# How the recurrence of a hybrid layer turns its rows: whole-array transposes for two chunks instead of 64x64 products for one

## The chip, the core and the metric

The kernel runs on one core of one Trainium2 chip. The time is device microseconds of one execution, and the number for a kernel is the median of its runs. TensorE (PE), ScalarE (ACT), VectorE (DVE) and GpSimd (POOL) each work through their own queue in order; SyncE (SP) starts DMAs. An instruction that waits on a semaphore holds up everything behind it on its engine.

## What is computed

Two blocks of a model run over 512 tokens of width 1024, the first with 256 context tokens ahead of them. The part in question is the mixer of the first layer, an RWKV-7 recurrence with 16 heads of 64, in both directions:

```python
def wkv7_scan(s0, r, w, kk, a, k, v):
    def step(s, inp):
        r_t, w_t, kk_t, a_t, k_t, v_t = inp
        s_kk = jnp.einsum('bhvk,bhk->bhv', s, kk_t)
        s = (s * w_t[:, :, None, :] - s_kk[..., None] * (kk_t * a_t)[:, :, None, :]
             + v_t[..., None] * k_t[:, :, None, :])
        return s, jnp.einsum('bhvk,bhk->bhv', s, r_t)
...
for d in range(2):
    flip = flip_time if d == 1 else identity
    yc, s_ctx = wkv7_scan(zero_state, *rwkv7_dir_inputs(cx, d, flip))
    yl, _ = wkv7_scan(s_ctx, *rwkv7_dir_inputs(lat, d, flip))
```

The rest (projections, a dense and an expert feed-forward layer, a pooling layer, the second block with two attentions) surrounds it and is not touched.

## The kernel before

`Kernel.pairs` computes the recurrence in chunks of 64 tokens: the 768 tokens are 12 chunks, the first four of them context, and both directions go together (`d` 0 and 1; `chunk_at(n, d)` is where step n of a direction lies, so that one walks up and the other down). Two heads share the 128 partitions, which makes eight pairs `p`. Partitions hold a head's 64 features, columns hold tokens.

For every chunk `n` there are steps of two kinds. The front depends on no other chunk: `score` (products of the scaled keys and removal vectors, FK from `sb_Pi`, FB from `sb_sg`, with FA and FR from `sb_ex_and_FR`), a mask product on VectorE (L1534), a diagonal and a first turned block on GpSimd (L1156, L1159), `first` on VectorE (L1538), `trans` (below), and then five levels of `X` and `T` that invert a triangular matrix: a product X on TensorE (L1299), its mask on VectorE (L1544), a product T on TensorE (L1311), its copy on ScalarE (L1450), and `turn` on VectorE (L1541). The chain carries the state from chunk to chunk: `W`, `U`, `Y`, `Z` (L1318 to L1356), each with a copy on ScalarE (L1454, L1458, L1467), and the state's product on VectorE (L1550).

`trans` turns the three operands of a chunk whose tokens have to be on partitions: the keys FK, the values `v` and the removal vectors FB. Each is multiplied, as 64x64 weights of one head, by the identity, so that a chunk costs 2 directions x 3 operands x 2 heads = 12 products into bank 4 of PSUM. One ScalarE instruction (L1446) copies all of it, 384 columns on 128 partitions, into `TR`, a part of the weight ring (`w_ring`). The next chunk's `trans` waits for that copy.

Features of a pair (`main` in the code: decay, in-context rate, normalised key, and so on; names begin with the engine: P, A, D, G) are computed while the pair before goes through its chunks. Their end is: `Pg` and `Ag` (gate product and its copy, L1199, L1399), GpSimd's products `kka`, `A`, `B`, then `kd0` and `kd1` on ScalarE (L1390), `kdk`, `K`, `R`, `kds`, `coefin` on GpSimd (L1099, L1102, L1108, L1111, L1114). The pair's first score waits for `K`.

The order on every engine comes out of one list. `quad(g)` writes down the front of four chunks and, between it, the chain of the four before; the features and the outputs of the pair before are then spread evenly over that list, by their index (`due`). So a front step that is added or taken away shifts where each feature stands. `rec` steps of a pair make three quads.

## Time and profile before

| | us |
|---|---|
| median of 3 runs | 3118.28 |
| the runs | 3116.97 to 3122.32 |
| the profiled execution, own time | 3119.06 |
| its span, first to last instruction | 3117.5 |
| TensorE busy in it | 2903.6 (93%) |
| VectorE busy | 1898.1 (61%) |
| ScalarE busy | 1391.4 (45%) |
| GpSimd busy | 527.2 (17%) |
| mean granted clock of TensorE | 0.978 |

The recurrence takes the stretch from about 325 to 1020 us. The busy shares are means over the whole program; what limits a stretch is seen from who waits there and for whom. The waits are put down to the releaser that came last. A TensorE product of float32 with 64x64 operands shows as two records, so the counts of records are twice those of the code; "x4" in a row merges neighbours of the same form. Matmuls overlap, so that a row's length is not the distance to the next.

### The profile page before, as it was taken

The numbers are of one execution on the slowest core, as the hardware profiler recorded it, in microseconds if no ns is written. First come the engines' busy times: TensorE is split into PE (matmuls) and PEld (weight loads), VectorE is DVE, ScalarE is ACT, GpSimd is POOL, SyncE is SP. The second block draws the span as 40 slices with busy tenths as digits, with TensorE's granted clock in tenths as the row PEclk, the third lists the DMA queues.
The fourth block names the chain that finished last, engine by engine and source line by source line (L and its number), as shares of the span: only waits on it lengthen the run. The fifth ranks groups of instructions, "written<-read, shape, count | busy, mean of one in ns | idle before, by whom it ended". The sixth has DMA issues, their size and how long they took to land. (4 is left out here: it accounts for less than half of the span.)

```text
span 3117.5 us, 66953 instructions
## 1 busy us (share of the span) xinstructions
PE 2903.6 (93%) x28881; PEld 2394.8 (77%) x28881; DVE 1898.1 (61%) x3015; ACT 1391.4 (45%) x2069; POOL 527.2 (17%) x482
## 2 busy tenths in 40 slices
PE   7899899999999889999989999999989977999999
PEld 2795788888878658887659999999965744668877
DVE  4841555556555347765667888888875156466652
ACT  1212445545544342221336777777744346333331
POOL 1001545555443010000001000000010035100000
PEclk9999999999999999999989999999999998999999
DMA  5553000000000266655328999999942210122222
GB/s 204 186 197 123 7 20 21 21 21 21 21 3 4 82 231 255 268 200 195 119 95 371 382 367 368 373 366 367 367 160 90 100 36 19 67 97 95 95 93 83
DMA packets 73859, 482.38 MB, mean 155 GB/s; under 512 B 11107, under 2 KB 13027, under 8 KB 32144
## 3 DMA queue, kind: packets, MB, share of 16 engines
q1 hardware_dynamic: 59360, 418.48, 35.6%
q0 software_dynamic: 11952, 51.91, 4.5%
q10 hardware_dynamic: 2304, 8.39, 0.7%
q8 instruction: 197, 3.23, 0.4%
q14 instruction: 46, 0.38, 0.0%
HBM read 457.20 MB, written 34.13 MB: 158 GB/s over the span
## 5 line engine op out<-in xcount | busy, mean ns | idle before, releaser
L2313 DVE TENSOR_TENSOR sb_moe_w_lo<-w_ring,sb_moe_w_hi 128x1408 fp32r<-128x1408 f32 (+1 forms) x132 | 255.3, 1934 | 71.6 <-ACT sb_moe_w_hi L2258 70.2
L2167 PE MATMUL ps<-sb_moe_w_hi,sb_x_feat_lo 128*128 128x352 f32 x832 | 273.4, 329 | 7.7 <-DVE sb_moe_w_lo L2313 7.6
L2169 PE MATMUL ps<-sb_moe_w_hi,sb_x_feat_hi 128*128 128x352 f32 x832 | 267.6, 322 | 0.0
L2168 PE MATMUL ps<-sb_moe_w_lo,sb_x_feat_hi 128*128 128x352 f32 x832 | 266.9, 321 | 0.0
L2258 ACT ACTIVATE sb_moe_w_hi<-w_ring 128x2816 fp32r<-128x2816 f32 x80 | 204.4, 2555 | 14.1 <-DMA w_ring<-w_moe_up 13.3
L1450 ACT ACTIVATE sb_tb<-ps 128x128 f32<-128x128 f32 x480 | 118.8, 277 | 117.1 <-PE ps L1311 116.9
L2167 PEld LDWEIGHTS ps<-sb_moe_w_hi,sb_x_feat_lo 128*128 128x128 f32 x832 | 156.2, 188 | 14.7 <-issue 14.4
L2167 PE MATMUL ps<-sb_moe_w_hi,sb_hid_feat_lo 128*128 128x256 f32 x572 | 163.2, 285 | 3.9 <-DVE sb_hid_feat_lo L2442 3.9
L2169 PE MATMUL ps<-sb_moe_w_hi,sb_hid_feat_hi 128*128 128x256 f32 x572 | 161.8, 283 | 0.0
L2168 PE MATMUL ps<-sb_moe_w_lo,sb_hid_feat_hi 128*128 128x256 f32 x572 | 161.8, 283 | 0.0
L1299 PE MATMUL ps<-sb_tb,w_ring 64*64 64x64 f32 x3840 | 146.4, 221 | 11.4 <-DVE sb_tb L1538 5.6
L2168 PEld LDWEIGHTS ps<-sb_moe_w_lo,sb_x_feat_hi 128*128 128x128 f32 x832 | 156.9, 189 | 0.0
L2169 PEld LDWEIGHTS ps<-sb_moe_w_hi,sb_x_feat_hi 128*128 128x128 f32 x832 | 156.2, 188 | 0.0
L1299 PEld LDWEIGHTS ps<-sb_tb,w_ring 64*64 64x64 f32 x3840 | 128.5, 136 | 33.5 <-DVE sb_tb L1538 15.2
L1541 DVE STREAM_TRANSPOSE sb_tb<-sb_tb 128x128 f32<-128x128 f32 x384 | 103.5, 298 | 83.3 <-ACT sb_tb L1450 82.2
L239 PE MATMUL ps<-sb_ffn_features,sb_hi_ffn 128*128 128x512 f32 x352 | 140.4, 399 | 6.8 <-DVE sb_ffn_features L388 4.2
L239 PE MATMUL ps<-sb_conv_hl,sb_hi_conv 128*128 128x512 f32 x352 | 140.3, 399 | 4.0 <-DVE sb_conv_hl L388 3.9
L241 PE MATMUL ps<-sb_conv_hh,sb_hi_conv 128*128 128x512 f32 x352 | 140.3, 399 | 0.0
L240 PE MATMUL ps<-sb_conv_hh,sb_lo_conv 128*128 128x512 f32 x352 | 138.6, 394 | 0.0
L241 PE MATMUL ps<-sb_ffn_features,sb_hi_ffn 128*128 128x512 f32 x352 | 137.8, 391 | 0.0
L240 PE MATMUL ps<-sb_ffn_features,sb_lo_ffn 128*128 128x512 f32 x352 | 137.7, 391 | 0.0
L1544 DVE TENSOR_TENSOR sb_xs<-ps,sb_mask_level 128x128 f32<-128x128 f32 x480 | 113.3, 272 | 39.8 <-PE ps L1299 38.7
(536 smaller groups left out, 7933.7 us busy)
## 6 DMA issues: line engine op xcount, KB each, us to landing
w_ring<-w_moe_up SPq DMA_DIRECT2D x67, 1408.0 KB, 8.6
sb_hm<-w_ada SPq DMA_DIRECT2D x48, 1024.0 KB, 7.0
w_ring<-w_ffn SPq DMA_DIRECT2D x22, 1024.0 KB, 4.9
w_ring<-w_up SPq DMA_DIRECT2D x22, 1024.0 KB, 4.8
sb_b_again<-w_moe_up SPq DMA_DIRECT2D x13, 1408.0 KB, 8.9
sb_hm<-w_moe_up SPq DMA_DIRECT2D x13, 1408.0 KB, 8.4
sb_t_again<-w_moe_up SPq DMA_DIRECT2D x13, 1408.0 KB, 8.2
w_ring<-w_moe_down SPq DMA_DIRECT2D x13, 1408.0 KB, 7.2
```

Source lines behind the costliest of these rows:

```text
L239: pe.matmul(out, w_hi[:, at:at + P], lo(k), start=(k == 0), stop=False)
L240: pe.matmul(out, w_lo[:, at:at + P], hi(k), start=False, stop=False)
L241: last = pe.matmul(out, w_hi[:, at:at + P], hi(k), start=False, stop=(k == KT - 1))
L1299: last = pe.matmul(ps[hh, i, d * CH:(d + 1) * CH], M[hh, d, 0, :], tb[hh, d, 0, :], start=True, stop=True)
L1450: S.activation(TB[:, s, i, :, int(lev == LAST), :], ps[:, i, 256:384].rearrange("p (d n) -> p d n", d=2), ACT.Copy).then_inc(*act_f.did("t ...
L1541: V.transpose(TB[:, s, i, :, 1, :], TB[:, s, i, :, 0, :]).then_inc(*dve_f.did(x))
L1544: V.tensor_tensor(Xs[:, i], ps[:, i, 0:P].rearrange("p (d n) -> p d n", d=2), mL[:, lev + 1, :, :], ALU.mult).then_inc(*dve_f.did("x" + x[ ...
L2167: pe.matmul(out, x_lo, w_hi, start=first, stop=False)
L2168: pe.matmul(out, x_hi, w_lo, start=False, stop=False)
L2169: return pe.matmul(out, x_hi, w_hi, start=False, stop=end)
L2258: S.activation(WH[:, s, :], raw[r], ACT.Copy).then_inc(rounded[s], 1)
L2313: return V.tensor_tensor(WL[:, s, w], raw[raw_at(c, i)[0]][:, w], WH[:, s, w].bitcast(F32), ALU.subtract)
```

## The change

- The keys and removal vectors are turned by `pe.transpose` of the whole 128x128 array: both heads and two neighbouring chunks in one instruction, in each direction. Four of them serve two chunks, and only the even step `trans` remains in the list.
- In PSUM the tokens of the first chunk are now on partitions 0 to 63 and those of the second on 64 to 127, with the heads side by side. ScalarE copies that in four instructions of 64 partitions and 256 columns each (L1470 of the new file), so that the rows land where the chain's products want them. The two directions walk the two chunks in opposite order, hence `i ^ d`.
- The values are turned once per pair, not once per chunk and direction: a new feature step `Pv` with six transposes into banks 6 and 7, and `Av` with four copies of 64 partitions and 384 columns into `VT` (L1212 and L1423 of the new file), both behind the copy of the gate and ahead of `GB` and the two scalings `kd`. TensorE's `v` waits for ScalarE's `g`, the next pair's `w0` for `v`, and W of the first chunk for `v`.
- Y no longer waits for the copies of the coming `trans`, and SyncE's loads and ScalarE's `w0` wait for other steps than the last `trans`.

```diff
-                "Ag", "GB", "Akd0", "Akd1", "Ark", "Gkdk", "GK", "GR", "Gkds", "Gcoefin"]
+                "Ag", "Pv", "Av", "GB", "Akd0", "Akd1", "Ark", "Gkdk", "GK", "GR", "Gkds", "Gcoefin"]
...
-                out += [(p, f"trans{n}") for n in cur[i:i + 1]]
+                out += [(p, f"trans{n}") for n in cur[i:i + 1 - i % 2]]
...
-            TR = ring.all[:, 8 * 512:16 * 512].rearrange("p (s i d o n) -> p s i d o n", s=2, i=4, d=2, o=4)
+            TR = ring.all[:, 8 * 512:12 * 512].rearrange("p (s i d o n) -> p s i d o n", s=2, i=4, d=2, o=2)
+            VT = ring.all[:, 12 * 512:12 * 512 + 2 * TOK].rearrange("p (u c n) -> p u c n", u=2, c=NCH)
...
+            def turned(tokens, h):
+
+                return ps[tokens, 4, :].rearrange("p (o h n) -> p o h n", o=4, h=2)[:, :, h, :]
...
-                        sp.wait_ge(pe_f.sem, pe_f.at(f"trans{NCH - 1}", p - 2))
+                        sp.wait_ge(f_pe.sem, f_pe.at("v", p - 2))
...
+                        if x == "v":
+                            pe.wait_ge(s_v[u], 16 * (p // 2 + 1))
+                            act("g")
+                            if p >= 2:
+                                pe.wait_ge(o_act.sem, o_act.at("root", p - 2))
+                            for c in range(NCH // 2):
+                                last = pe.transpose(ps[:, 6 + c // 3, c % 3 * P:(c % 3 + 1) * P], V2[:, u, c * P:(c + 1) * P],
+                                                    self.con("id"))
+                            return last
...
-                        M, tr, tb, x2 = LK[:, s, i], TR[:, s, i], TB[:, s, i], Xs[:, i]
-                        FA, FB, FK, FR, v = EX[:, p % 3], SG[:, u], PI[:, u], FR2[:, u], V2[:, u, :]
+                        M, tr, tb, x2 = LK[:, s, i], [TR[:, s, i ^ d, d] for d in range(2)], TB[:, s, i], Xs[:, i]
+                        FA, FB, FK, FR = EX[:, p % 3], SG[:, u], PI[:, u], FR2[:, u]
...
-                            if n == 0:
-                                pe.wait_ge(s_v[u], 16 * (p // 2 + 1))
                             if n:
-                                pe.wait_ge(act_f.sem, act_f.at(f"tr{n - 1}", p))
+                                pe.wait_ge(act_f.sem, act_f.at(f"tr{n - 2}", p))
                             elif p:
-                                pe.wait_ge(act_f.sem, act_f.at(f"tr{NCH - 1}", p - 1))
+                                pe.wait_ge(act_f.sem, act_f.at(f"tr{NCH - 2}", p - 1))
                             if n == 0 and p:
                                 pe.wait_ge(act_c.sem, act_c.at(f"Y{7}", p - 1))
                             if n == 4 and p:
                                 pe.wait_ge(act_c.sem, act_c.at(f"Y{NCH - 1}", p - 1))
                             for d in range(2):
-                                for o, src in ((1, FK[:, d, at(d)]), (2, v[:, at(d)]), (3, FB[:, d, at(d)])):
-                                    for hh in heads:
-                                        to = 256 * d + o * CH
-                                        last = pe.matmul(ps[hh, 4, to:to + CH], src[hh], ident[hh, hh], start=True, stop=True)
+                                first = min(chunk_at(n, d), chunk_at(n + 1, d))
+                                for o, w in enumerate((FK, FB)):
+                                    to = (2 * d + o) * P
+                                    last = pe.transpose(ps[:, 4, to:to + P], w[:, d, first:first + P], ident)
...
+                            else:
+                                pe.wait_ge(f_act.sem, f_act.at("v", p))
...
-                                    last = pe.matmul(ps[hh, 5, to:to + CH], M[hh, d, 2, :], tr[hh, d, 2, :], start=True, stop=(n == 0))
+                                    last = pe.matmul(ps[hh, 5, to:to + CH], M[hh, d, 2, :], VT[hh, u, chunk_at(n, d) // CH, :], start=True, stop=(n == 0))
...
-                            if n < 8:
-                                pe.wait_ge(act_f.sem, act_f.at(f"tr{(n | 3) + 4}", p))
-                            elif p + 1 < N:
-                                pe.wait_ge(act_f.sem, act_f.at(f"tr{(n | 3) - 8}", p + 1))
...
+                        if x == "v":
+                            pe("v")
+                            if p >= 2:
+                                act.wait_ge(pe_c.sem, pe_c.at(f"Y{NCH - 1}", p - 2))
+                            for parity, tokens in enumerate(heads):
+                                for side, hh in enumerate(heads):
+                                    last = S.activation(
+                                        VT[hh, u, :, :].rearrange("p (g c q) n -> p g c q n", g=2, c=3, q=2)[:, :, :, parity, :],
+                                        ps[tokens, 6:8, 0:3 * P].rearrange("p g (c h n) -> p g c h n", c=3, h=2)[:, :, :, side, :],
+                                        ACT.Copy)
+                            return last
...
-                            S.activation(TR[:, s, i, :, 1:4, :], ps[:, 4, :].rearrange("p (d o n) -> p d o n", d=2, o=4)[:, :, 1:4, :],
-                                         ACT.Copy).then_inc(*act_f.did(f"tr{n}"))
+                            for b, tokens in enumerate(heads):
+                                for h, hh in enumerate(heads):
+                                    last = S.activation(TR[hh, s, i + b].rearrange("p d o n -> p (d o) n"), turned(tokens, h), ACT.Copy)
+                            last.then_inc(*act_f.did(f"tr{n}"))
```

The head of the second quad on TensorE, in pair 3, from the third chunk's score on (`sb_sg` and `sb_Pi` are the operands FB and FK, `sb_ysum` that of the output's mean). Before:

```order
L1275 MATMUL ps<-sb_ex_and_FR,sb_sg 64x128 x2
L1275 MATMUL ps<-sb_ex_and_FR,sb_Pi 64x128 x2
L1328 MATMUL ps<-sb_ws,sb_tb 64x64 x4
L1291 MATMUL ps<-sb_consts,sb_Pi 64x64 x2
L1291 MATMUL ps<-sb_consts,sb_v 64x64 x2
L1291 MATMUL ps<-sb_consts,sb_sg 64x64 x2
L1291 MATMUL ps<-sb_consts,sb_Pi 64x64 x2
L1291 MATMUL ps<-sb_consts,sb_v 64x64 x2
L1291 MATMUL ps<-sb_consts,sb_sg 64x64 x2
L1214 MATMUL ps<-sb_ysum,sb_consts 128x512
L1299 MATMUL ps<-sb_tb,w_ring 64x64 x16
```

After, from the last chunk's score on:

```order
L1290 MATMUL ps<-sb_ex_and_FR,sb_sg 64x128 x2
L1290 MATMUL ps<-sb_ex_and_FR,sb_Pi 64x128 x2
L1290 MATMUL ps<-sb_ex_and_FR,sb_sg 64x128 x2
L1290 MATMUL ps<-sb_ex_and_FR,sb_Pi 64x128 x2
L1343 MATMUL ps<-sb_ws,sb_tb 64x64 x4
L1229 MATMUL ps<-sb_ysum,sb_consts 128x512
L1312 MATMUL ps<-sb_tb,w_ring 64x64 x16
```

Between U (L1328, now L1343) and the first X product (L1299, now L1312) only the mean's product stands, where six pairs of small products preceded it.

ScalarE in the third quad of pair 2, around the copy of the gate (`sb_g`) and the two scalings (`sb_a`). Before:

```order
L1454 ACTIVATE sb_ws<-ps 128x128
L1458 ACTIVATE sb_Us<-ps 128x128
L1450 ACTIVATE sb_tb<-ps 128x2x64 x3
L1399 ACTIVATE sb_g<-ps 128x512
L1450 ACTIVATE sb_tb<-ps 128x2x64
L1467 ACTIVATE sb_Y<-ps 128x2x64
L1390 ACTIVATE sb_a<-sb_a,sb_omka,sb_params 128x768
L1454 ACTIVATE sb_ws<-ps 128x128
L1450 ACTIVATE sb_tb<-ps 128x2x64
L1390 ACTIVATE sb_a<-sb_a,sb_omka,sb_params 128x768
```

After:

```order
L1478 ACTIVATE sb_ws<-ps 128x128
L1482 ACTIVATE sb_Us<-ps 128x128
L1410 ACTIVATE sb_g<-ps 128x512
L1474 ACTIVATE sb_tb<-ps 128x2x64 x4
L1423 ACTIVATE w_ring<-ps 64x6x64 x4
L1491 ACTIVATE sb_Y<-ps 128x2x64
L1401 ACTIVATE sb_a<-sb_a,sb_omka,sb_params 128x768
L1478 ACTIVATE sb_ws<-ps 128x128
L1474 ACTIVATE sb_tb<-ps 128x2x64 x2
L1401 ACTIVATE sb_a<-sb_a,sb_omka,sb_params 128x768
```

The copy of the gate moved ahead of the T copies, the four copies of the values stand in front of Y's, and the second scaling follows two T copies, not one.

VectorE at the end of the second quad of pair 2, around the normalised key (`sb_kk`). Before:

```order
L1541 STREAM_TRANSPOSE sb_tb<-sb_tb 128x2x64 x3
L1544 TENSOR_TENSOR sb_xs<-ps,sb_mask_level 128x128
L1541 STREAM_TRANSPOSE sb_tb<-sb_tb 128x2x64
L1544 TENSOR_TENSOR sb_xs<-ps,sb_mask_level 128x128 x3
L1492 SCALAR_TENSOR_TENSOR sb_kk<-sb_kk,sb_kq 128x768
L1550 TENSOR_TENSOR sb_Z<-ps,sb_pend 128x128
L1534 TENSOR_TENSOR w_ring<-ps,sb_mask_score 128x512 x4
```

After:

```order
L1565 STREAM_TRANSPOSE sb_tb<-sb_tb 128x2x64 x3
L1568 TENSOR_TENSOR sb_xs<-ps,sb_mask_level 128x128
L1565 STREAM_TRANSPOSE sb_tb<-sb_tb 128x2x64
L1568 TENSOR_TENSOR sb_xs<-ps,sb_mask_level 128x128 x2
L1516 SCALAR_TENSOR_TENSOR sb_kk<-sb_kk,sb_kq 128x768
L1568 TENSOR_TENSOR sb_xs<-ps,sb_mask_level 128x128
L1574 TENSOR_TENSOR sb_Z<-ps,sb_pend 128x128
L1558 TENSOR_TENSOR w_ring<-ps,sb_mask_score 128x512 x4
```

The normalised key's product moved ahead of the fourth mask product (`sb_xs`).

## Rows read from the trace of the kernel before

**Rows 1.** Busy time by stretch, one quad each. Columns: stretch, length, busy PE, PEld, DVE, ACT, POOL, clock, DMA share, GB/s.

```profile
591.56:625.26 33.70, 30.01 (x700) 24.38 (x696) 16.54 (x54) 15.92 (x42) 10.82 (x14) 1.00 0.01 3
...
625.26:651.40 26.14, 24.23 (x664) 21.90 (x662) 21.20 (x59) 12.59 (x38) 9.23 (x13) 1.00 0.01 3
...
651.40:680.99 29.59, 28.64 (x860) 26.98 (x857) 13.63 (x50) 17.30 (x51) 25.53 (x17) 1.00 0.16 51
```

**Rows 2.** Groups by line in the recurrence. Columns: form and count, busy us, mean ns, idle before.

```profile
L1291 PE MATMUL ps<-sb_consts,sb_Pi 64*64 64x64 f32 x768 | 56.1, 221 | 1.1
...
L1446 ACT ACTIVATE w_ring<-ps 128x384 f32<-128x384 f32 x96 | 47.0, 490 | 81.4 <-PE ps L1291 81.4
```

**Rows 3.** In order of time, expert stage: start us, us, engine, line, operands.

```profile
1664.46 0.60 PE L2162 MATMUL ps<-sb_consts,sb_hid_rows 128*128 128x128 f32 x4
...
1683.16 1.04 PE L2156 MATMUL ps<-sb_consts,sb_x_in 128*128 128x128 f32 x8
...
2284.48 0.39 ACT L2306 ACTIVATE sb_y_rows_out<-ps 128x256 f32<-128x256 f32 x1 [0.99 <-PE ps L2169]
...
2284.76 2.56 ACT L2258 ACTIVATE sb_moe_w_hi<-sb_t_again 128x2816 fp32r<-128x2816 f32 x1
```

**Rows 4.** In order of time, head of the first quad of pair 3.

```profile
586.67 2.35 POOL L1108 TENSOR_TENSOR sb_ex_and_FR<-sb_cs,sb_r 128x1024 f32<-128x1024 f32 x1
...
591.56 0.46 POOL L1156 TENSOR_TENSOR w_ring<-w_ring,sb_id_twice 128x128 f32<-128x128 f32 x1
...
595.80 0.45 PE L1299 MATMUL ps<-sb_tb,w_ring 64*64 64x64 f32 x8 [0.29 <-DVE sb_tb L1538]
...
596.18 1.56 PE L1173 MATMUL ps<-sb_tw,sb_w_pair 128*128 128x384 f32 x4
```

**Rows 5.** In order of time, head of the second quad of pair 3.

```profile
624.27 0.28 PE L1291 MATMUL ps<-sb_consts,sb_Pi 64*64 64x64 f32 x4
...
624.97 0.39 PE L1275 MATMUL ps<-sb_ex_and_FR,sb_sg 64*64 64x128 f32 x4
...
629.23 0.40 PE L1328 MATMUL ps<-sb_ws,sb_tb 64*64 64x64 f32 x8
...
629.44 0.69 DVE L1534 TENSOR_TENSOR w_ring<-ps,sb_mask_score 128x512 f32<-128x512 f32 x1 [0.88 <-PE ps L1275]
...
630.05 0.94 DVE L1489 RECIPROCAL sb_kk<-sb_kk 128x128 f32<-128x128 f32 x1
...
631.31 1.15 PE L1299 MATMUL ps<-sb_tb,w_ring 64*64 64x64 f32 x32
```

**Rows 6.** In order of time, end of the second and head of the third quad, pair 2.

```profile
558.17 0.65 DVE L1544 TENSOR_TENSOR sb_xs<-ps,sb_mask_level 128x128 f32<-128x128 f32 x3
...
558.75 1.16 DVE L1492 SCALAR_TENSOR_TENSOR sb_kk<-sb_kk,sb_kq 128x768 f32<-128x768 f32 x1
...
567.48 0.91 PE L1299 MATMUL ps<-sb_tb,w_ring 64*64 64x64 f32 x24
```

**Rows 7.** Third quad of pair 2 in order of time, then GpSimd's waits in the recurrence.

```profile
573.32 0.28 ACT L1458 ACTIVATE sb_Us<-ps 128x128 f32<-128x128 f32 x1 [0.55 <-PE ps L1328]
...
575.40 0.59 ACT L1399 ACTIVATE sb_g<-ps 128x512 f32<-128x512 f32 x1
...
578.66 1.02 ACT L1390 ACTIVATE sb_a<-sb_a,sb_omka,sb_params 128x768 f32<-128x768 f32 x1
...
579.76 3.44 POOL L1099 TENSOR_TENSOR sb_a<-sb_a,sb_k 128x1536 f32<-128x1536 f32 x1 [1.26 <-ACT sb_a L1390]
...
POOL sb_a L1099 <- ACT sb_a L1390: 8.1, 7, 1.7
```

**Rows 8.** In order of time, before pair 0.

```profile
314.61 1.94 ACT L1390 ACTIVATE sb_a<-sb_a,sb_omka,sb_params 128x768 f32<-128x768 f32 x2
...
318.12 3.42 POOL L1099 TENSOR_TENSOR sb_a<-sb_a,sb_k 128x1536 f32<-128x1536 f32 x1
```

**Rows 9.** Busy time by stretch, a low clock in pair 5.

```profile
782.00:786.00 4.00, 4.00 (x67) 3.19 (x65) 1.23 (x5) 1.35 (x3) 0.00 (x0) 0.57 0.00 0
```

More of the change, by code:

```diff
@@ L1333, in _ @@
                                 for hh in heads:
[L1334 removed]
+                                    pe.matmul(ps[hh, 5, to:to + CH], tr[d][hh, 0, :], VT[hh, u, chunk_at(n, d) // CH, :], start=True, stop=False)
                                 if n:
@@ L1370, in feature @@
                             if x == "w0" and p >= 2:
-                                act.wait_ge(pe_f.sem, pe_f.at(f"trans{NCH - 1}", p - 2))
+                                act.wait_ge(pe_f.sem, pe_f.at(f"score{NCH - 1}", p - 2))
                             if x == "a0" and p:
```

11 lines of the change are left out of this document (5 added, 6 removed).

## The prediction

> **What bounds the kernel now.** I read the table by stretches first. The recurrence over eight pairs of heads runs in quads of four chunks, and a steady pair takes 33.70 + 26.14 + 29.59 = 89.4 us. The three stretches of [rows 1] are its quads. TensorE is busy for 30.0 of 33.7, 24.2 of 26.1 and 28.6 of 29.6 us, so a saving on TensorE looks like a saving of time. The groups by line then give the object of the change: each of three operands is turned by 768 TensorE records, at eight a chunk [rows 2]. Last I read the instructions in order of time at the head of each quad, to see who is late once TensorE is quicker. There the answer changes. In the first quad GpSimd is late, in the second and third the mask, diagonal and first-turn steps, and in the third GpSimd waits on ScalarE in addition.
>
> **The turning itself.** A chunk's twelve small products (24 records) take 624.97 - 624.27 = 0.70 us [rows 5], or 1.40 us for two chunks. A 128x128 transpose is in the trace in another stage: eight take 1.04 us and four 0.60 us, so one adds 0.11 us [rows 3]. Four give 0.44 us. A full-array instruction behind 64x64 ones starts later than their pace allows: eight records at 0.70/24 each need 0.23 us, yet the next group starts 0.38 us on [rows 4], 0.15 us lost. Leaving again I put at 0.10 us, an estimate between nothing and the loss on entry. So a group of four costs 0.44 to 0.74 us; I take 0.69 us. TensorE saves about 0.7 us for two chunks, 4.3 us a pair, and pays 0.66 + 0.25 = 0.9 us for the six transposes of the values.
> The Trainium skill, page "TensorEngine Tiling (Array Packing)", Key Properties, says that a change of tiling mode drains TensorE. The trace's 0.15 us agrees with it, and over 48 groups of rows and 8 of values it speaks against this change by some 14 us of TensorE's time, which the 0.69 and 0.9 us hold already.
>
> **ScalarE's copies.** A copy of 384 columns takes 0.49 us [rows 2], and one of 256 takes 0.39 us with the next instruction 0.28 us after its start [rows 3]. No row has 64 partitions. Between half of 0.28 (if partitions counted) and 0.39 us, I take 0.28, since the row's columns are the same. Four copies take about 1.2 us where two took 0.98. The second group of transposes now waits for them, but score, W and score lie between. Those are long enough: from 624.97 to 629.23 [rows 5] there are three scores, W and two turnings, so a score takes (4.26 - 1.40 - 0.24)/3 = 0.87 us, and the two scores alone give 1.7 us for 0.2 us of signal and 1.2 us of copies. The values' four copies of 384 columns take 4 x 0.385 = 1.5 us (the overlap of [rows 3] taken from 0.49) and stand ahead of the two scalings at L1390.
>
> **Edits that cost nothing.** W, Z and Y read the values from another place, with as many products as before. Y's wait for the next quad's rows is dropped; its copy of U, for which it waits anyway, comes later on ScalarE than theirs. SyncE's loads for the pair after next wait for the values' transposes instead of the last turning, which is earlier, and for the bonus of the pair as before: at most 51 GB/s run there [rows 1], and nobody waits for them.
>
> **First quad of a pair: nothing gained.** GpSimd finishes the last score operand at 586.67 and its own next steps at 591.56, and only then begins the diagonal steps of four chunks, back to back. TensorE's fourth X product waits for them until 595.80 [rows 4]. Everything the cheaper turning saves before 595.80 becomes waiting. This quad moves only with GpSimd.
>
> **Second quad: 0.7 us gained, then 0.8 us lost.** TensorE reaches the last score sooner by 2.10 - 1.38 = 0.7 us. The fourth turning, 0.70 us, is gone too, but it lay under the chain mask product 629.44, reciprocal 630.05, first turn, X product 631.31 [rows 5], which takes as long as before. So 0.7 us. At the end of this quad the order on VectorE moves. Before, the three last level-4 mask products run at 558.17 and the 1.16 us product of L1492 behind them [rows 6]. After, it stands ahead of the fourth, so the fourth T product is late by 1.16 us less the 0.4 us that TensorE spends on the others: 0.8 us, between nil and 1.16.
>
> **Third quad: 0.7 us gained, 1.7 us lost.** Again 0.7 us at the scores, and the first X product, at 567.48 [rows 6], stands behind the same chain without the reciprocal. Later the new steps stand in the way. TensorE's transposes of the values wait for ScalarE's copy of the gate, which is queued behind the copy of U: 0.2 us for the signal (the mask product of the last score starts 0.21 us after TensorE goes on to U, [rows 5]), 0.28 and then 0.59 us [rows 7], some 1.05 us after U, with only two T products (0.46 us) between: 0.6 us idle. Then 0.9 us of transposes. The second scaling at L1390 moves behind one more T product, 0.2 us. It began at 578.66, and GpSimd, which needs it at 579.76, stood idle for it for 1.26 us; that wait is in all seven transitions, 8.1 us in all [rows 7]. So 0.6 + 0.9 + 0.2 = 1.7 us pass on one for one to GpSimd's last operand, to 591.56 and to 595.80, the bound of the next pair. The values' copies themselves stay inside this, as ScalarE waits there for TensorE's T products anyway.
>
> **Sum.** A steady pair: -0.7 + 0.8 - 0.7 + 1.7 = +1.1 us. Six of them: +6.6. Pair 0 has no second-quad outputs; the 0.7 us of each start go into a 3.45 us product of GpSimd that now stands among its diagonal steps, and 0.9 + 0.46 us reach the scaling: +1.3. Before pair 0 the two scalings at 314.61 end at 316.55, 1.6 us ahead of GpSimd's need at 318.12 [rows 8]; 0.2 + 0.9 + 0.2 + 1.5 us in front of them leave 1.3 late: +1.3. Pair 7 has no features behind it, only two starts of 0.7: -1.4. Together +7.8 us on the profiled execution's own 3119.06 us, which stands 0.8 us above the median 3118.28. I forecast **3127 us**, own range 3121 to 3133.
>
> **Rivals.**
> TensorE bounds all. Its share of 97% in the third quad speaks for it [rows 1]; the waits of [rows 4, 5] speak against. It would save 8 x (4.3 - 0.9) = 27 us: 3092.
> The values come free. If the copy of the gate is done in time, and the scaling keeps its lead, the 1.7 us shrink to nil. Then a pair gives -0.6, in all about -5: 3114. For it: ScalarE is busy for only 17.3 of 29.6 us [rows 1]. Against: GpSimd waits for just this scaling.
> The clock falls more often, the rival on the slower side beyond mine. In three of the seven first quads with features the granted clock drops for some 4 us from 2.4 to 1.2 GHz, mostly behind an idle TensorE: 0.57 over 4 us loses 4 x 0.43 = 1.7 us (one of the three is shown in [rows 9]). More idle time could bring it in all seven: 4 x 1.7 = 7 us more, 3134. It decides only if the falls follow idling and not chance.
> The transposes don't come cheap. A plain full-array product of float32 takes 1.56 us for two times 384 columns [rows 4], 0.26 us for 128. At that price each of the 192 + 48 transposes costs 0.15 us more, 36 us, perhaps half of it under the waits: 3145. The eight in 1.04 us speak against.
>
> **Chances.** Forecast 0.53, values free 0.2, clock 0.15, TensorE bound 0.08, dear transposes 0.04. About 0.2% (6.2 us) is what a measurement of this kernel can tell from no change: 3112.0 to 3124.5. The forecast's own range lies 0.35 of its 0.53 above 3124.5 and 0.18 within; the clock case and the dear transposes are slower; the free values are within for 0.18 of 0.2. Faster 0.10, within 0.36, slower 0.54. The range 3112 to 3138 leaves out the last rival, TensorE's bound and the tails.
>
> **What would show it.** Right: transposes 0.11 us apart; 64-partition copies of 0.39 us; in first quads the fourth X product still released by GpSimd's chain; idle TensorE of 0.6 us before the values' transposes; GpSimd's wait at L1099 (its new line) of about 3 us instead of 1.26; the second quad's last T product waiting for VectorE; a recurrence longer by some 8 us, all else unchanged. Wrong: X products starting with no wait at the heads of quads (then TensorE bounds, and the time falls), a scaling no later than before, or 64-partition copies far from 0.39 us.

## The result, and the profile after

| | median us | runs (lowest to highest) |
|---|---|---|
| before | 3117.6 | 4 (3114.3 to 3122.3) |
| changed | 3137.6 | 4 (3134.1 to 3138.4) |

The ratio is 1.0058, with a 95% interval of 1.0044 to 1.0071: the change makes the kernel slower by 14 to 22 us. The profiled execution of the changed kernel has a span of 3132.5 us and its own time is 3134.06, the shortest of the four; against the 3119.06 of before that is 15.0 us more. All of it lies in the recurrence. From the first diagonal step to the first one of the last quad it takes 1014.72 - 328.97 = 685.8 us, where it took 998.99 - 329.89 = 669.1, 16.7 us more. Third quads hold 11.5 us of that (5.6 of them pair 0's), first quads 5.9, and second quads give back 0.7.

The table by stretches, for the quads of the same steady pair as in [rows 1]:

```profile
596.78:632.02 35.24, 30.05 (x608) 23.12 (x610) 16.33 (x53) 15.80 (x42) 10.81 (x14) 0.95 0.13 42
632.02:658.24 26.22, 23.66 (x578) 20.24 (x574) 20.65 (x59) 14.17 (x43) 9.36 (x13) 1.00 0.01 3
658.24:688.89 30.65, 28.25 (x764) 25.58 (x758) 14.09 (x51) 20.76 (x62) 25.51 (x16) 1.00 0.01 3
```

The first quad grew from 33.70 to 35.24 us, the second from 26.14 to 26.22, the third from 29.59 to 30.65. The granted clock of the first is 0.95. It is so in all of pairs 1 to 6: their first quads take 35.20 to 35.25 us. Before, those of pairs 3, 4 and 6 took 33.7 us, those of pairs 2 and 5, with a fall of the clock, 35.1, and that of pair 1, with a fall too, 37.15. Pair 1 is thus no steady pair, and its first quad got shorter. In the kernel before, GpSimd's third and fourth diagonal steps waited there for the mask products of scores that TensorE was late with (it is busy for 90% or more of each of the quad's first ten microseconds):

```profile
409.92 0.46 POOL L1156 TENSOR_TENSOR w_ring<-w_ring,sb_id_twice 128x128 f32<-128x128 f32 x1 [0.59 <-DVE w_ring L1534]
...
411.42 0.45 POOL L1156 TENSOR_TENSOR w_ring<-w_ring,sb_id_twice 128x128 f32<-128x128 f32 x1 [0.51 <-DVE w_ring L1534]
```

In the changed kernel the four steps of that quad follow each other without a wait.

The groups by line and form over the recurrence, which answer to [rows 2] (the copies of the rows, half of their transposes, and the X products; 315 to 1060 us):

```profile
L1470 ACT ACTIVATE w_ring<-ps 64x256 f32<-64x256 f32 x192 | 72.7, 378 | 49.0 <-PE ps L1304 47.3
...
L1304 PE MATMUL ps<-sb_consts,sb_Pi 128*128 128x128 f32 x96 | 26.7, 304 | 0.7
...
L1312 PE MATMUL ps<-sb_tb,w_ring 64*64 64x64 f32 x3840 | 150.2, 222 | 33.0 <-DVE sb_tb L1562 25.4 <-ACT sb_tb L1474 6.8
```

A 64-partition copy takes 378 ns; four of them in a row take 1.55 us. The transposes are as cheap as forecast. X products now stand behind 33.0 us of idle TensorE, 25.4 of them until the first turn of their operand (before's row has 11.4 and 5.6).

The first quad's head, where [rows 4] was read, on TensorE in order of time:

```profile
596.98 1.10 PE L1220 MATMUL ps<-sb_t,sb_consts 128*128 128x512 f32 x2 [0.21 <-POOL sb_t L1119]
...
598.17 0.45 PE L1312 MATMUL ps<-sb_tb,w_ring 64*64 64x64 f32 x8
...
599.12 0.45 PE L1312 MATMUL ps<-sb_tb,w_ring 64*64 64x64 f32 x8 [0.50 <-DVE sb_tb L1562]
...
600.06 0.45 PE L1312 MATMUL ps<-sb_tb,w_ring 64*64 64x64 f32 x8 [0.49 <-DVE sb_tb L1562]
...
601.02 0.45 PE L1312 MATMUL ps<-sb_tb,w_ring 64*64 64x64 f32 x8 [0.50 <-DVE sb_tb L1562]
...
602.48 2.79 PE L1178 MATMUL ps<-sb_tw,sb_w_pair 128*128 128x384 f32 x4
```

TensorE has nothing left to do and waits 0.5 us at each of three X products, for GpSimd's diagonal steps. The same time in slices of 1 us (slice; its length; busy time and instructions of TensorE, its weight loads, VectorE, ScalarE, GpSimd; granted clock; DMA share; GB/s):

```profile
597.00:598.00 1.00, 1.00 (x2) 0.24 (x2) 0.20 (x2) 0.77 (x3) 0.92 (x3) 1.00 0.00 0
598.00:599.00 1.00, 0.52 (x9) 0.31 (x8) 0.36 (x2) 0.00 (x0) 0.92 (x3) 1.00 0.00 0
599.00:600.00 1.00, 0.45 (x8) 0.31 (x8) 0.37 (x3) 0.00 (x0) 0.92 (x3) 1.00 0.00 0
600.00:601.00 1.00, 0.45 (x8) 0.31 (x8) 0.94 (x4) 0.00 (x0) 0.92 (x3) 1.00 0.04 8
601.00:602.00 1.00, 0.98 (x26) 0.98 (x28) 0.81 (x4) 0.00 (x0) 1.00 (x1) 0.80 0.35 49
602.00:603.00 1.00, 1.00 (x12) 0.86 (x10) 0.00 (x0) 0.28 (x1) 0.80 (x1) 0.50 0.79 261
603.00:604.00 1.00, 1.00 (x3) 0.42 (x2) 0.00 (x0) 0.00 (x0) 0.00 (x0) 0.50 1.01 361
604.00:605.00 1.00, 1.00 (x3) 0.25 (x1) 0.00 (x0) 0.00 (x0) 0.00 (x0) 0.50 1.01 310
```

Behind 3 us of this half idle TensorE the clock goes to 0.50, that is from 2.4 to 1.2 GHz, for some 3.4 us. The decay products at 602.48 fall into it and take 2.79 us for four, where the four in [rows 4] take 1.56 at the full clock. In the changed kernel this happens at the X products of pairs 2 to 7, in pairs 2 to 6 at the same spot each time, once in pair 1 behind the wait of the second decay product for ScalarE's sigmoid (below: the sigmoid's wait), and once in pair 0's third quad: eight falls, of which pair 7's lasts 6.8 us, twice as long as the others. Before there were three, all behind the sigmoid's wait ([rows 9] is one of them). Not counted here is one more in pair 0's first quad, behind the sigmoid's wait in both kernels.

The third quad, where [rows 7] was read, on TensorE, ScalarE and GpSimd (each engine's rows in order of time), and the row on GpSimd's wait out of the list of waits (in total, times, longest):

```profile
577.54 0.63 PE L1324 MATMUL ps<-sb_xs,sb_tb 64*64 64x64 f32 x16
...
577.93 0.59 ACT L1410 ACTIVATE sb_g<-ps 128x512 f32<-128x512 f32 x1
...
578.62 0.85 PE L1212 MATMUL ps<-sb_consts,sb_v 128*128 128x128 f32 x6 [0.44 <-issue]
...
579.39 0.68 PE L1324 MATMUL ps<-sb_xs,sb_tb 64*64 64x64 f32 x16
...
580.30 1.97 ACT L1423 ACTIVATE w_ring<-ps 64x384 f32<-64x384 f32 x4
...
582.46 1.02 ACT L1401 ACTIVATE sb_a<-sb_a,sb_omka,sb_params 128x768 f32<-128x768 f32 x1
...
583.85 1.04 ACT L1401 ACTIVATE sb_a<-sb_a,sb_omka,sb_params 128x768 f32<-128x768 f32 x1
...
584.97 3.44 POOL L1104 TENSOR_TENSOR sb_a<-sb_a,sb_k 128x1536 f32<-128x1536 f32 x1 [3.07 <-ACT sb_a L1401]
```
```profile
POOL sb_a L1104 <- ACT sb_a L1401: 26.7, 7, 8.2
```

TensorE waits ahead of the values' six transposes for the copy of the gate (the row names the issue as the cause, but the transposes have that wait in the code and start at 578.62, when the copy has ended at 578.52), ScalarE's four copies follow, and right behind them come the scalings. GpSimd waits 3.07 us for the second scaling where it waited 1.26 [rows 7]; over the seven transitions it is 26.7 us, 8.1 before.

The end of the second quad, where [rows 6] was read:

```profile
561.74 0.45 DVE L1568 TENSOR_TENSOR sb_xs<-ps,sb_mask_level 128x128 f32<-128x128 f32 x2
...
562.11 0.94 DVE L1516 SCALAR_TENSOR_TENSOR sb_kk<-sb_kk,sb_kq 128x768 f32<-128x768 f32 x1
...
562.97 0.28 DVE L1568 TENSOR_TENSOR sb_xs<-ps,sb_mask_level 128x128 f32<-128x128 f32 x1
...
563.31 0.45 PE L1324 MATMUL ps<-sb_tb,sb_xs 64*64 64x64 f32 x8 [0.52 <-DVE sb_xs L1568]
```

The product of the normalised key at 562.11 now stands ahead of the last mask product, and the last T product waits 0.52 us for it.

Last, GpSimd in pair 0's third quad:

```profile
381.99 0.46 POOL L1161 TENSOR_TENSOR w_ring<-w_ring,sb_id_twice 128x128 f32<-128x128 f32 x1 [8.11 <-DVE w_ring L1558]
...
382.93 3.45 POOL L1097 TENSOR_TENSOR sb_ex_and_FR<-sb_ex_and_FR,sb_kk 128x1536 f32<-128x1536 f32 x1
...
386.33 0.47 POOL L1161 TENSOR_TENSOR w_ring<-w_ring,sb_id_twice 128x128 f32<-128x128 f32 x1
...
400.84 3.46 POOL L1104 TENSOR_TENSOR sb_a<-sb_a,sb_k 128x1536 f32<-128x1536 f32 x1 [8.22 <-ACT sb_a L1401]
```

A 3.45 us product now stands between the first and the second diagonal step, where before all four diagonal steps came first. This quad took 25.0 us and takes 30.7.

### The profile page after: what moved, and what is told of

Read it like the earlier page. It is cut to its first block and busy times, and to the rows that moved or that the text cites. A ratio compares the mean times of both kernels' runs of the same rounds, so it can differ in the third digit from the quotient of the medians.

```text
span 3132.5 us, 62959 instructions
## 1 busy us (share of the span) xinstructions
PE 2890.6 (92%) x26817; PEld 2359.5 (75%) x26817; DVE 1893.2 (60%) x3015; ACT 1430.6 (46%) x2197; POOL 527.6 (17%) x482
## 5 line engine op out<-in xcount | busy, mean ns | idle before, releaser
L1312 PE MATMUL ps<-sb_tb,w_ring 64*64 64x64 f32 x3840 | 150.2, 222 | 33.0 <-DVE sb_tb L1562 25.4
L1312 PEld LDWEIGHTS ps<-sb_tb,w_ring 64*64 64x64 f32 x3840 | 129.0, 136 | 67.7 <-DVE sb_tb L1562 43.0
```

Source lines behind the costliest of these rows:

```text
L1312: last = pe.matmul(ps[hh, i, d * CH:(d + 1) * CH], M[hh, d, 0, :], tb[hh, d, 0, :], start=True, stop=True)
```

## The experiments

"First", "second", "third" are the lengths of a steady pair's quads in the run's profile, from a quad's first diagonal step to the next quad's; where first quads have two lengths, the second one is with a fall of the clock. "Recurrence" goes from the first of these steps to that of the last quad, and falls are counted over it from pair 0's third quad on, as stretches with a granted clock below 1. Quads, recurrence and falls are those of one execution, the profiled one. Its time can lie some us from the median (3121.1 against 3129.5 in e5_order_kept, 3095.7 against 3102.1 in e12_head_one_fill), and the number of falls need not be the same in the others.

| kernel | median us | ratio to before (95%) | first | second | third | pair 0's third | recurrence | falls |
|---|---|---|---|---|---|---|---|---|
| before | 3116.8 to 3119.2 | 1 | 33.7 / 35.1 | 26.1 | 29.6 | 25.0 | 669.1 | 3 |
| changed | 3137.6 | 1.0058 (1.0044 to 1.0071) | 35.2 | 26.2 | 30.6 | 30.7 | 685.8 | 8 |
| e1_values_only | 3132.5 | 1.0045 (1.0032 to 1.0059) | 33.7 / 35.2 | 26.1 | 30.3 | 29.1 | 676.2 | 5 |
| e2_less_work | other work later | | 33.7 / 35.2 | 26.1 | 29.6 to 30.3 | 25.0 | 667.8 | 3 |
| e3_more_work | 3130.0 | 1.0041 (1.0026 to 1.0057) | 33.6 / 35.2 | 26.2 | 30.6 | 30.7 | 680.6 | 5 |
| e4_values_late | 3132.1 | 1.0041 (1.0028 to 1.0055) | 35.2 / 36.7 | 25.9 | 28.7 | 24.9 | 680.1 | 7 |
| e5_order_kept | 3129.5 | 1.0031 (1.0019 to 1.0043) | 33.7 / 35.3 | 25.5 | 30.8 | 26.3 | 672.8 | 4 |
| e6_late_kept | 3132.8 | 1.0058 (1.0041 to 1.0075) | 37.2 / 38.8 | 25.5 | 28.8 | 24.1 | 685.5 | 10 |
| e7_late_kept_fill | 3123.9 | 1.0023 (1.0014 to 1.0033) | 35.7 / 37.3 | 25.5 | 28.8 | 24.1 | 676.5 | 4 |
| e8_before_fill | 3118.2 | 1.0009 (0.9998 to 1.0021) | 33.7 | 26.1 | 29.6 | 25.0 | 668.2 | 0 |
| e9_values_at_head | 3110.5 | 0.9966 (0.9952 to 0.9980) | 33.7 / 35.3 | 25.5 | 28.8 | 24.5 | 657.8 | 2 |
| e10_at_head_fill | 3110.1 | 0.9969 (0.9957 to 0.9981) | 34.7 | 25.5 | 28.8 | 24.5 | 659.9 | 0 |
| e11_after_fill | 3128.8 | 1.0025 (1.0012 to 1.0038) | 33.6 | 26.2 | 30.6 | 29.1 | 673.7 | 0 |
| e12_head_one_fill | 3102.1 | 0.9951 (0.9935 to 0.9967) | 33.7 | 25.5 | 28.8 | 24.5 | 652.9 | 0 |

(The median of before is that of the runs made beside each group of experiments. In e6_late_kept every first quad has a fall, in some two; the two lengths are those with one and with two. In e4_values_late the fall of pair 7 lasts twice as long as the others, as in the changed kernel.)

### Is the clock part of the loss?

e3_more_work, the changed kernel:

```diff
-                                for o, w in enumerate((FK, FB)):
+                                for o, w in ((0, FK), (1, FB)) * (3 if n < 4 else 1):
```

> The changed kernel, with each transpose of a first quad's rows issued three times: 0.88 us more TensorE work per group, two groups a pair, 14 us in all, and the same output. Theory of the clock: TensorE then reaches the X products late enough to stand idle for less, the falls behind the X products of pairs 2 to 6 (0.70 to 0.76 over 4 us) are gone, and the time falls by 5 to 9 us, from 3137.6 to about 3130, though there is more work. Rival (falls have another cause): 3137.6 if GpSimd hides the extra work, up to 3151 if not.

Measured: 3130.0 us, 7.6 below the changed kernel, with more work for TensorE. Two slices of 4 us, one at the X products of pair 3 (600 to 604, where the clock was 0.70 in the changed kernel), one of pair 2:

```profile
600.00:604.00 4.00, 3.50 (x60) 2.47 (x60) 2.04 (x7) 0.28 (x1) 3.16 (x4) 1.00 0.46 130
516.00:520.00 4.00, 4.00 (x51) 3.18 (x52) 1.09 (x5) 1.35 (x4) 0.00 (x0) 0.68 0.00 1
```

No first quad has a fall at its X products any more. Pairs 2, 4, 5 and 6 have one further on, behind the sigmoid's wait, as they had at times in the kernel before. The recurrence is 5.2 us shorter: the falls of pairs 1, 3 and 7 and of pair 0's first quad are gone.

e2_less_work, the kernel before (20 of 48 small products left out per first quad):

```diff
+                                    if p and n in (1, 3) and (d, o) != (1, 3):
+                                        continue
```

> The kernel before, with 20 of the 48 small products that turn the first quads' operands left out (ten each at the second and fourth chunk, pairs 1 to 7), so that TensorE has 1.2 us less to do ahead of the X products. That part of the computation is missing; nothing else moves. Theory that idle TensorE at the head of a first quad brings the clock down: more than three falls in the seven first quads, up to all seven, each 1.7 us: 3119 to 3125 us, slower with less work. Rival that falls come by chance or from elsewhere: 3117.6, same. Rival that TensorE bounds the first quads: 7 x 1.2 us less, 3109.

The recurrence alone can be read: since the expert stage works on other values, it does more (896 products in a group, 832 before), and the whole takes 3172.6 us. Within the recurrence there were three falls again, all behind the sigmoid's wait, and none at the X products; first quads without a fall stayed at 33.7 us. So TensorE does not bound the first quad, as forecast, except that of pair 1, which took 36.31 us instead of 37.15, with a fall in both. But the expected added falls did not come. TensorE's busy times in 1 us slices show why this is a weaker trial than it was meant to be: from the first diagonal step of pair 3 on they are 1.00, 1.00, 0.49, 0.45, 0.77 here, and 0.80, 0.74, 0.45, 0.45, 0.76 in the changed kernel. In e5_order_kept they are 0.82, 0.89, 0.45, 0.45, 0.78 in pair 3, which has the fall, and the same to 0.01 in pair 4, which has none. So chance has a part in it.

e8_before_fill, the kernel before, and e11_after_fill, the changed kernel with this (waiting there for `tr2`) and e3_more_work's edit:

```diff
                         if x == "w1":
+                            if p > 1:
+                                pe.wait_ge(act_c.sem, act_c.at("Y8", p - 2))
+                                pe.wait_ge(act_f.sem, act_f.at("tr3", p - 1))
+                                for _ in range(14):
+                                    pe.transpose(ps[:, 4, 0:P], W[:, 0:P], self.con("id"))
                             act("w0")
```

> The kernel before with the same fourteen transposes in the same idle time of TensorE, and nothing else. Its first quads fell three times in seven in the profile, always behind this idle time. Theory of the clock: no falls there, all steady first quads take 33.7 us, and the time is 3 to 6 us below that of the kernel before, about 3113, with more work. Rival: 3118, or above it by up to 9 us if the added work isn't hidden.

The falls are gone from the six quads that have the transposes; one stays in pair 0's first quad, which has none. The first quad of pair 5, which took 35.14 us with a fall:

```profile
770.46:804.14 33.68, 31.47 (x702) 25.66 (x700) 16.57 (x53) 16.02 (x42) 10.79 (x14) 1.00 0.01 3
```

Yet the time is that of the kernel before. The three quads that lost their fall are 3.6 us shorter together. Against that stand third quads of 31.59, 29.88 and 30.05 us in three pairs, 2.3 us more in sum, and 0.9 us in pair 7's first quad, so that the recurrence gains 0.9 us. In the first of the three third quads TensorE's row is

```profile
482.45 0.27 PE L1304 MATMUL ps<-sb_tb,w_ring 64*64 64x64 f32 x1 [1.13 <-issue]
```

an idle time of 1.13 us that the profile puts to the issue of instructions and not to another engine; GpSimd then waits 3.27 us for the scaling instead of 1.69. The expectation missed: no fall, but no gain in the whole (the interval, 0.9998 to 1.0021, leaves room for no more than a gain of 0.6 us). Where such an idle time comes from, and whether the added instructions bring it, is open.

> The changed kernel with both kinds of fill and nothing else: the transposes of the first quads' rows issued three times (as in e3_more_work), and fourteen unread transposes between the two decay products (as in e8_before_fill). The output is the same. Theory (falls of the clock are the second half of the loss): first quads of pairs 1 to 6 go from 35.2 to 33.7 us, second and third quads stay at 26.2 and 30.6, and the time is some 3137.6 - 7 x 1.5 = 3127 us, 7 to 11 below the changed kernel, with some 24 us more of TensorE's work. Rival: more work costs time, 3138 or more.

```profile
597.44:631.07 33.63, 31.41 (x655) 25.14 (x654) 16.30 (x53) 16.58 (x44) 10.81 (x14) 1.00 0.13 44
...
657.29:687.93 30.64, 28.28 (x750) 25.89 (x745) 13.88 (x50) 19.92 (x59) 25.53 (x17) 1.00 0.02 4
```

No fall from pair 0's third quad on, and 33.63 us for the first quad of pair 3, with the DMA share of the changed kernel (the loads that now run under the fall are not its cause); second and third stay as in the changed kernel. The recurrence takes 685.8 - 673.7 = 12.1 us less than in the changed kernel. By quads that is 1.6 us in each of pairs 2 to 6, 1.5 in pair 0's third, 1.9 in pair 7 with the long fall, and only 0.5 in pair 1, where the tripled transposes may cost something themselves. This separates the two parts of the loss, to within a microsecond. Without its three falls the recurrence before would take 664.6 to 665.5 us (an estimate, by 1.5 us a fall or by the 3.6 us of e8_before_fill), so that 8 to 9 of the 16.7 us are steps that come late, and the rest, again some 8 us, are falls of the clock. The medians agree: e11_after_fill is 9.6 us above before.

### Which part of the change costs?

e1_values_only: the rows are turned chunk by chunk as before, with two of the three operands; Y keeps its wait for the next rows.

```diff
-                                for o, w in enumerate((FK, FB)):
-                                    to = (2 * d + o) * P
-                                    last = pe.transpose(ps[:, 4, to:to + P], w[:, d, first:first + P], ident)
+                                for o, src in enumerate((FK[:, d, at(d)], FB[:, d, at(d)])):
+                                    for hh in heads:
+                                        to = 256 + (2 * d + o) * CH
+                                        last = pe.matmul(ps[hh, 4, to:to + CH], src[hh], ident[hh, hh], start=True, stop=True)
```

> The values are turned once per pair as in the change; the rows are turned chunk by chunk with small products, as before. Theory (the loss has two parts: values' steps ahead of the scalings, some 1 us a pair, and more falls of the clock at the heads of first quads, brought by TensorE being early there): about 3117.6 + 7 to 10 us, 3125 to 3128, with GpSimd's wait for the scaled gate near 3 us a pair, and falls of the clock hardly more than the three of before, since TensorE is only 0.9 us earlier at the head of a quad (four chunks of 0.23 us). Rival (the rows' whole-array transposes and their 64-partition copies carry the loss): 3118 within 2 us.

Measured 3132.5 us, more than the 3125 to 3128 expected: five falls instead of three, and 29.1 us in pair 0's third quad. With the values' steps alone the steady third quad takes 30.3 us, and GpSimd's wait over the seven transitions is 22.2 us, the most of the changed kernel's 26.7:

```profile
POOL sb_a L1104 <- ACT sb_a L1405: 22.2, 7, 6.6
```

e5_order_kept: the turning that falls away is still counted as a place when features and outputs are spread, and the values' steps are not.

```diff
-                out += [(p, f"trans{n}") for n in cur[i:i + 1 - i % 2]]
+                out += [(p, ("trans", "hold")[i % 2] + str(n)) for n in cur[i:i + 1]]
...
+        plan = [x for x in plan if not str(x[2]).startswith("hold")]
+        plan = [y for x in plan for y in [x] + ([("feature", x[1], "Pv"), ("feature", x[1], "Av")] if x[2] == "Ag" else [])]
```

> The changed kernel with the features and outputs at exactly the places among the recurrence's steps that they had before: the turnings that fall away still count as places, and the values' two steps are put in behind the copy of the gate without being counted. Theory: the shift of the places matters only in pair 0's third quad (30.7 us, of which some 2.6 us from GpSimd's 3.45 us product that stands among its diagonal steps) and at the ends of second quads (0.8 us each by the prediction): 3137.6 less 3 to 7 us, 3131 to 3135; the falls of the clock stay. Rival that the shift carries the whole loss: 3118 to 3122.

```profile
628.58:654.08 25.50, 23.21 (x578) 20.04 (x574) 21.18 (x59) 13.57 (x42) 9.20 (x12) 1.00 0.01 3
654.08:684.92 30.84, 28.20 (x756) 25.48 (x751) 13.71 (x50) 21.66 (x63) 25.51 (x17) 1.00 0.01 3
```

Measured 3129.5 us, 8 below the changed kernel and a little better than expected; that the falls stay missed, as there are four instead of eight. Its profiled recurrence is 13.0 us shorter: 4.4 us in second quads, 5.8 in pair 0 with one fall fewer, most of the rest in quads that lost their fall. The second quad takes 25.50 us, the 0.7 us gained at its start with nothing lost at its end. Pair 0's third quad takes 26.3 us, 29.1 in e11_after_fill without a fall: the new order, with GpSimd's product among the diagonal steps, cost 2.9 us there, and 1.3 in pair 0's first quad (29.9 against 28.6, both with a fall). The third quad of a steady pair stays at 30.8, and GpSimd's wait at 3.27 us.

### Where can the values' steps stand?

e4_values_late and e6_late_kept put them between the third and fourth X product of the next quad, the second with the order kept; e7_late_kept_fill adds the fourteen transposes. The transposes then wait for the pair's bonus instead of the copy of the gate, and in the last pair the features that stand in its first quad are spread over fewer places.

```diff
+        plan = [y for x in plan for y in [x] + ([("feature", x[1], "Pv"), ("feature", x[1], "Av")] if x[2] == "X0.2" else [])]
...
-        feats = main + late
+        feats = main + late + ["Pv", "Av"]
```

> The changed kernel with the values' transposes and copies moved out of the third quad, where they stand ahead of the scalings, into the first quad of the next pair, between its third and fourth X product, where TensorE waits for GpSimd's chain anyway (they are not counted among the places of the others). Theory: the third quad goes from 30.64 to about 29.4 us, since the scaling is no longer behind 0.6 us of idle time, 0.9 us of transposes and the copies; TensorE stands idle for less at the X products, so fewer falls of the clock (each 1.5 us by first quads of 35.2 against 33.7): 8 x 1.2 = 10 us and up to 10 more, 3118 to 3128. Rival (the third quad's loss comes from elsewhere, such as the copies of 64 partitions at its head): 3137 again.

> Both at once: the values late as in e4_values_late, and features and outputs at the places of before as in e5_order_kept. Theory: first quad 33.7 (35.2 with a fall), second 25.5, third some 29 us, so a steady pair of 88.2 without falls against 89.4 before: 3108 to 3118, faster than before by up to 0.3%. Rival (the first quad pays for what the others gain, as GpSimd's chain or ScalarE's copies come late there): 3118 to 3125.

> As e6_late_kept, with fourteen transposes more (their output is overwritten unread) put on TensorE between the two products of the decay's features in the first quads of pairs 1 to 6, where it stands idle for 2.1 us waiting for ScalarE: some 1.5 us of work each. Theory of the clock: the falls that come 11 to 12 us after a first quad's start, behind that idle time, are gone; falls behind the X products may stay. Some 3 falls of 1.5 us fewer: 4 us below e6_late_kept. Rival (falls don't follow idling): the same as e6_late_kept or slower.

All three missed: 3132.1 us where 3118 to 3128 was expected, 3132.8 where it was 3108 to 3118, and 3123.9. The third quad falls to 28.7 or 28.8 us, but the first pays for it, 1.5 to 2 us without a fall. ScalarE's and TensorE's rows of pair 2's first quad in e7_late_kept_fill show it:

```profile
504.98 1.98 ACT L1429 ACTIVATE w_ring<-ps 64x384 f32<-64x384 f32 x4 [2.59 <-PE ps L1218]
...
507.05 1.53 PE L1181 MATMUL ps<-sb_tw,sb_w_pair 128*128 128x384 f32 x4 [1.73 <-issue]
...
512.00 0.90 ACT L1392 ACTIVATE sb_sg<-ps,sb_params 128x768 f32<-128x768 f32 x1
```

The first decay product stands 1.73 us idle until the values' copies have read the two banks (it waits for them in the code, and they end at 506.96), and the sigmoid behind it comes 11.6 us after the first diagonal step (500.40), where before it was 601.15 - 591.56 = 9.6. e6_late_kept has ten falls, and e7_late_kept_fill, with the same order and the transposes, four; it is 9 us faster, 4 us were expected.

e9_values_at_head: the order kept, the values' steps right ahead of their own pair's first score.

```diff
+        plan = [y for x in plan for y in ([("feature", x[1], "Pv"), ("feature", x[1], "Av")] if x[2] == "score0" else []) + [x]]
...
-        feats = main + late
+        feats = main + ["Pv", "Av"] + late
```

> The changed kernel with features and outputs at the places of before (as in e5_order_kept) and the values' transposes and copies right ahead of the first score of their own pair, so behind all of GpSimd's scalings and ahead of the decay products. Theory: TensorE's 0.9 us there end before GpSimd's diagonal steps ask for the scores, ScalarE's 2 us lie in its idle time, and the first product of the decay no longer waits for them, as it did in e6_late_kept and e7_late_kept_fill (first quad 35.7 without a fall): first quad 33.7, or 35.2 with a fall, second 25.5, third 28.8: a steady pair of 88.0 without falls, 89.4 before. 3108 to 3116. Rival (ScalarE's copies at the end of the third quad hold up the last T copies and the next pair's row copies, so that the X products come late): 3118 to 3124.

Measured 3110.5 us, ratio 0.9966 (0.9952 to 0.9980): faster than both kernels, and within the 3108 to 3116 expected. Two rows of ScalarE and two of GpSimd from one third quad, and the row on GpSimd's waits:

```profile
572.74 1.02 ACT L1404 ACTIVATE sb_a<-sb_a,sb_omka,sb_params 128x768 f32<-128x768 f32 x1
...
573.83 3.44 POOL L1107 TENSOR_TENSOR sb_a<-sb_a,sb_k 128x1536 f32<-128x1536 f32 x1 [1.27 <-ACT sb_a L1404]
...
582.51 1.98 ACT L1426 ACTIVATE w_ring<-ps 64x384 f32<-64x384 f32 x4 [1.22 <-PE ps L1215]
...
585.65 0.45 POOL L1164 TENSOR_TENSOR w_ring<-w_ring,sb_id_twice 128x128 f32<-128x128 f32 x1
```
```profile
POOL sb_a L1107 <- ACT sb_a L1404: 7.6, 6, 1.3
```

The second scaling and the wait for it are again as before (1.27 us), and ScalarE's copies stand at 582.51, behind an idle time of 1.22 us, over by 584.49.

> As e9_values_at_head, with both fills of e11_after_fill. Theory: 88.0 us for each steady pair with no fall: 3102 to 3108, the fastest of all. Rival: as e9_values_at_head or slower by what of the 24 us of added work isn't hidden.

Measured 3110.1 us, above the 3102 to 3108 expected: no fall, but first quads of 34.7 to 35.3 us, as the tripled transposes now come on top of the values' ones.

> As e9_values_at_head, with only the fourteen unread transposes between the two decay products; the first quads' row transposes are issued once. Theory: in e10_at_head_fill the tripled transposes cost the first quads 0.9 us each (34.66 against 33.73 us), since the values' transposes already fill the idle time there; without them first quads take 33.7 us with no fall, and the time is 2 to 4 us below e9_values_at_head, 3106 to 3108. Rival: no difference from e9_values_at_head, 3110.5, as its falls were only two of seven.

```profile
579.82:613.52 33.70, 31.14 (x650) 24.83 (x652) 16.45 (x54) 17.25 (x47) 10.80 (x13) 1.00 0.13 44
613.52:639.04 25.52, 23.14 (x578) 19.97 (x575) 21.17 (x59) 13.54 (x42) 9.21 (x13) 1.00 0.01 3
639.04:667.88 28.84, 26.79 (x736) 24.44 (x730) 13.57 (x50) 20.48 (x59) 25.53 (x17) 1.00 0.02 4
```

Measured 3102.1 us, ratio 0.9951 (0.9935 to 0.9967), lower than the 3106 to 3108 expected, with no fall in the recurrence and a pair of 88.06 us, where it was 89.4. It is the fastest kernel of the study, 35 us below the changed one. Against e9_values_at_head its profile has 4.9 us less in the recurrence, all of it from three falls (pairs 4 and 6, and pair 0's first quad). That is about the gain that was expected. The other 10.6 us between the two profiles lie outside the recurrence, where the code is the same, and this execution is the fastest of six that lie at 3095.7 to 3098.2 or at 3106.0 to 3107.7. How much of the 8 us between the medians belongs to the edit is therefore open.

## Why the prediction was right and where it was wrong

The direction held: slower was forecast at 0.54. The range of 3112 to 3138 held by 0.4 us, which is luck; the forecast's own range, 3121 to 3133, did not. Nor did the size: 8 us were forecast, 18 to 20 came. Over the profiled recurrence 6.5 us were forecast (7.8 without the 1.3 ahead of pair 0) and 16.7 measured. Of the 10.2 us between them pair 0 has 4.9, pair 7 has 2.7 and pairs 1 to 6 have 2.6. In part these are steps that were sized wrong, in part falls of the clock.

- **First quad, "nothing gained", "This quad moves only with GpSimd": here the prediction failed.** What TensorE saved did become waiting, as forecast, but waiting is not free there: it brings the clock down. In pairs 2 to 6 the quad takes 1.6 us more than one without a fall. That was the third rival, "The clock falls more often", held at 0.15. It was priced at 1.7 us a fall (1.5 measured). Its sum, 3134 us, is the time of the profiled execution, but by luck, as it has too small a term for pair 0. The error was to set it beside the forecast as an alternative; it is a consequence of the forecast's own first step. e3_more_work and e11_after_fill show it: more work, less time. That less work by itself brings the falls is not shown: in e2_less_work they did not come. The reading behind the rival was off by one too: in the kernel before four of the seven first quads have a fall, those of pairs 0, 1, 2 and 5.
- **First quad of pair 1: taken for a steady one.** There TensorE was late and not GpSimd (the two rows of GpSimd's waits in the section on the result), and the change saved 37.15 - 35.20 = 1.95 us, with a fall in both kernels. This miss lies on the other side and hides part of the loss.
- **The turning.** A group of four transposes and the change of mode: in one group of pair 2's third quad the last four score records ahead of the turning start at 592.76 and take 0.12 by their pace, the transposes start at 592.97, 593.14, 593.25 and 593.36 (0.11 apart), and the next score at 593.56: 0.68 us against 0.69 forecast. The values' six take 579.39 - 578.62 = 0.77 us, 0.9 forecast. The Trainium skill's page "TensorEngine Tiling (Array Packing)", Key Properties, lets the array drain on a change of mode; the trace agrees with some 0.1 us on each side.
- **ScalarE's copies: too cheap.** Four take 1.55 us, 1.2 were taken; the values' four 1.97, not 1.5. The row copies stayed hidden.
- **Second quad: right.** 0.7 us gained and 0.7 lost behind the normalised key's product; e5_order_kept has only the gain (25.50 against 26.14).
- **Third quad: right in sum, wrong inside.** +1.0 was forecast and +1.05 measured. The idle time ahead of the values' transposes (0.6 forecast, 0.44 in the row) and GpSimd's wait (about 3 forecast, 3.07) are there. But from the copy of the gate to the second scaling it is 583.85 - 577.93 = 5.9 us, where it was 3.3, so 2.7 more and not 1.7: "The values' copies themselves stay inside this" is wrong, the scaling starts right behind them. The other miss is on the same side as the gain: the copy of the gate comes 11.8 us after the quad's first diagonal step and came 13.4 after it, so 1.6 us earlier, not 0.7. In e5_order_kept, with the old places, it is 12.7, the forecast 0.7 to 0.8. With the values' steps elsewhere, 30.8 goes to 28.8: their price is 2.0 us.
- **Pair 0: mis-sized, the largest single miss.** +1.3 us was forecast and +6.2 measured; without the fall in its third quad it is 29.9 + 23.1 + 29.2 - 77.5 = 4.7. The product of GpSimd among the diagonal steps was named, but counted as taking only the 0.7 us gained of each start; by e5_order_kept the new order costs 2.9 us in the third quad and 1.3 in the first. The wait ahead of pair 0 is 1.56 us, 1.3 forecast; its effect on the total is not readable, as the recurrence starts anywhere from 326.6 to 333.3 us in these runs.
- **Pair 7: half, and then a fall.** -1.4 was forecast. In e11_after_fill, without falls, it is -0.6: its first quad takes 22.97 us as before, so only the second start counts. In the changed kernel it is +1.3, as the long fall costs 1.9 us.
- **Other rivals.** TensorE as the bound is out but for the first quad of pair 1, and dear transposes are out. The values coming free is out for the place where the change puts them, and true for the place of e9_values_at_head.

## What to carry to other kernels

A saving on an engine that then waits is at best nothing, and on TensorE it cost here: look at how thin its work becomes there, since a fall of the clock may be dearer than the saving. Look also at the first and the last pass of a loop: two thirds and more of what the forecast missed in the recurrence lay there, not in the steady pairs. Where steps are spread by a count, removing one moves all others, so judge the new order apart from the new work. A step with slack (the values are needed a quad later) goes where neither its engine's queue nor its banks are wanted: with the old order kept, the same new steps gave +0.3% in one place (e5_order_kept) and -0.3% in another (e9_values_at_head).

## What was not expected of the hardware

- The clock falls without a long stand of TensorE. Three waits of 0.5 us between short products stood ahead of the fall in each of pairs 2 to 6 of the changed kernel, while behind the sigmoid's wait, of some 2 us, it fell in three of six first quads in e2_less_work. A fall shows as 0.50 in every 1 us slice inside it and costs 1.5 us in these quads.
- Fourteen unread transposes, 1.5 us of work, in the sigmoid's wait left no fall behind it in any of the six quads of e8_before_fill, e10_at_head_fill, e11_after_fill and e12_head_one_fill.
- Copies of 64 partitions by 256 columns out of PSUM started 0.39 us apart, with nothing of the overlap that the 128-partition copies of [rows 3] show (one pair, 0.28 apart for the same columns). The Trainium skill, page "ScalarE: Activation LUTs", section on what a table load costs, has back-to-back activations overlap by some 93 ns; the pair of [rows 3] agrees with 0.39 - 0.28 = 0.11 us, these four do not.
